# Latent attention with rotary keys: tiles of scores issued two ahead, values one behind, context tiles in one batch, one joint query product

## The diff under test

- The attention tiles of the context queries leave the loop: their eight score products, one maximum over all eight, eight exponentials, one inversion, one multiplication with a broadcast, eight transposes, two copies and eight value products are a batch ahead of it.
- The loop has 32 tiles of latent queries. Scores run two tiles ahead. For each tile there are value products of its own, five of 128 columns, issued one tile behind; they wait for the copies of that tile's transposes. Two sets of transposed tiles are kept (slots 52, 53) and two banks for outputs (6, 7).
- The copy of the first four pieces of a tile's transposes goes from ACT to DVE (L1759); ACT keeps the fifth. Normalisation remains on DVE, one tile ahead.
- The scale is folded into the query norm weights, and the maximum is written negated, so L1686 goes away.
- The 96 and the 32 columns of query weights are put side by side by POOL (four copies, semaphore `ml_uq`), so that one product of 128 columns gives plain, rotary and partner part. DVE reads the partner part from partitions 96 to 127 of the same bank.
- Value products (of `c_kv` with the weights) come before the key products, and the last copies waited for are those of the keys.

The diff, cut (declarations of slots and counts, and lines that only rename, are left out):

```diff
@@ gpsimd
+                pool.wait_ge(S("ml_sq"), at("ml_sq", l, 1))
+                pool.wait_ge(S("sw_in"), at("sw_in", l, 16))
+                for k in range(2):
+                    wide = W[:, ML_UQ[k] * T:ML_UQ[k] * T + MH * P].rearrange("p (h c) -> p h c", h=MH)
+                    for at_, n, col in ((W_UQ, QK, 0), (W_UQR, ROPE, QK)):
+                        part_ = sw[:, at_ + k * MH * n:at_ + (k + 1) * MH * n].rearrange("p (h c) -> p h c", h=MH)
+                        last = nc.gpsimd.tensor_copy(wide[:, :, col:col + n], part_)
+                last.then_inc(S("ml_uq"), 1)
@@ tensor
+                pe.wait_ge(S("ml_uq"), at("ml_uq", l, 1))
...
-                        mm(ps[0:QK, 2 * u, 0:LAT], w, cq[:, SEQ:T], start=(k == 0), stop=(k == 1))
-                        mm(ps[0:QK, 2 * u + 1, 0:SEQ], w, cq[:, 0:SEQ], start=(k == 0), stop=(k == 1))
-                        last = mm(ps[64:96, 4 + u, 0:LAT], wr, cq[:, SEQ:T], start=(k == 0), stop=(k == 1))
+                        mm(ps[:, 2 * u, 0:LAT], w, cq[:, SEQ:T], start=(k == 0), stop=(k == 1))
+                        last = mm(ps[:, 2 * u + 1, 0:SEQ], w, cq[:, 0:SEQ], start=(k == 0), stop=(k == 1))
...
+                def scores(n):
+                    h, j = divmod(n, ML_QT)
+                    if n >= 2:
+                        pe.wait_ge(S("ml_e"), at("ml_e", l, n))
+                    b, q0 = 2 * (n % 2), SEQ + j * P
+                    for hf in range(2):
+                        last = mm(ps[:, b + hf, 0:HALF], qt[0:QK, h, q0:q0 + P],
+                                  kt[0:QK, h, SEQ + hf * HALF:SEQ + (hf + 1) * HALF], start=True, stop=True)
+                    last.then_inc(S("ml_s"), 1)
+
+                def turn(n):
+                    pe.wait_ge(S("ml_no"), at("ml_no", l, n + 2))
+                    pe.wait_ge(S("ml_n"), at("ml_n", l, n + 1))
+                    pe.wait_ge(S("ml_pt"), at("ml_pt", l, n + 1))
+                    for k in range(5):
+                        last = pe.transpose(ps[:, 4 + k // 4, (k % 4) * P:(k % 4 + 1) * P],
+                                            slot(ML_P[n % 2])[:, k * P:(k + 1) * P], ident)
+                    last.then_inc(S("ml_t"), 1)
+
+                def values(n):
+                    h, j = divmod(n, ML_QT)
+                    pe.wait_ge(S("ml_n"), at("ml_n", l, n + 2))
+                    pe.wait_ge(S("ml_pt"), at("ml_pt", l, n + 2))
+                    if j == 0:
+                        pe.wait_ge(S("ml_of"), at("ml_of", l, max(h, 1)))
+                    r_ = slice(64 * (h % 2), 64 * (h % 2) + 64)
+                    for k in range(5):
+                        last = mm(ps[r_, 6 + h % 2, j * P:(j + 1) * P], values_of(1 + k, h),
+                                  slot(ML_PT[n % 2])[:, k * P:(k + 1) * P], start=(k == 0), stop=(k == 4))
+                    if j == ML_QT - 1:
+                        last.then_inc(S("ml_o"), 1)
...
+                for n in range(ML_TILES):
+                    if n + 2 < ML_TILES:
+                        scores(n + 2)
                     if n:
                         values(n - 1)
-                values(MH * NT - 1)
+                    turn(n)
+                values(ML_TILES - 1)
@@ scalar
+                for n in range(ML_TILES):
+                    sc.wait_ge(S("ml_t"), at("ml_t", l, n + 2))
+                    if n == 0:
+                        sc.wait_ge(S("ml_o"), at("ml_o", l, 1))
+                    copy(slot(ML_PT[n % 2])[:, 512:640], ps[:, 5, 0:P]).then_inc(S("ml_pt"), 1)
+                    if n + 2 < ML_TILES:
+                        exponent(n + 2)
@@ vector
-                    tt(tmp[:, 0:LAT], ps[64:96, 4 + u, 0:LAT], sin_, ALU.mult)
+                    tt(tmp[:, 0:LAT], ps[96:128, 2 * u, 0:LAT], sin_, ALU.mult)
...
-                        v.tensor_reduce(st8[:, s:s + 1], ps[:, b:b + 2, 0:HALF], AX.XY, ALU.max)
-                    ve.drain()
-                    ts(st8[:, s + 1:s + 2], st8[:, s:s + 1], -MLA_SCALE, None, ALU.mult).then_inc(S("ml_m"), 1)
...
+                    v.tensor_reduce(st8[:, s:s + 1], ps[:, b:b + 2, 0:HALF], AX.XY, ALU.max, negate=True
+                                    ).then_inc(S("ml_m"), 1)
...
+                for n in range(ML_TILES):
+                    h, j = divmod(n, ML_QT)
+                    if n + 2 < ML_TILES:
+                        maxima(n + 2)
+                    if n + 1 < ML_TILES:
+                        inverse_sum(n + 1)
+                    ve.wait_ge(S("ml_t"), at("ml_t", l, n + 2))
+                    cp(slot(ML_PT[n % 2])[:, 0:512], ps[:, 4, :]).then_inc(S("ml_n"), 1)
+                    if j == 0 and h:
+                        outputs(h - 1)
+                outputs(MH - 1)
```

195 lines of the change are left out of this document (91 added, 104 removed).

## What the kernel has to compute

```python
q = (rms_norm(c_q, q_norm_w) @ w_uq).reshape(B, L, 8, 64 + 32)      # 64 plain, 32 rotary columns per head
k_nope, v = mla_expand(rms_norm(c_kv, kv_norm_w), w_ukv)            # 64 and 64 columns per head
s = (einsum(q_nope, k_nope) + einsum(q_pe, k_pe)) * MLA_SCALE       # 96 ** -0.5
pr = softmax(s, axis=-1)
o = einsum('bhqk,bkhd->bqhd', pr, v)
```

## Where the time went without the edit

| | before |
|---|---|
| median of 3 runs | 4391.02 us (4386.44 to 4398.83) |
| profiled execution, its own time | 4392.76 us |
| its span (first to last instruction) | 4391.0 us |
| PE / DVE / ACT busy | 80% / 31% / 15% of the span |
| mean granted TensorE clock | 0.830 of full |
| chain that ended last | PE 77%, DVE 15%, ACT 3% |

### Profiler output for the unedited kernel

The page is one execution under the profiler, slowest core; times in us unless marked ns, Lnnn a source line. Parts: engine busy times, 40 slices in busy tenths (PEclk is TensorE's granted clock), DMA queues, the critical chain, the costliest instruction groups (busy, mean ns, idle before and its releaser), DMA issues.

```text
span 4391.0 us, 42778 instructions
## 1 busy us (share of the span) xinstructions
PE 3495.9 (80%) x18195; PEld 2470.1 (56%) x18195; DVE 1376.0 (31%) x2292; ACT 679.4 (15%) x1156; POOL 58.6 (1%) x78
## 2 busy tenths in 40 slices
PE   8795677658878869999796577647777769999995
PEld 3794433346656769987596443327666734444442
DVE  0216642353343342210324653254353320000002
ACT  1312122210010131110212213220000220000000
POOL 0000000000000000000000000000000010000000
PEclk9996576678877789999897677667676879999997
DMA  9210000002111011211021000000000139889985
GB/s 375 77 68 10 1 2 0 0 20 77 49 48 39 34 39 69 75 67 67 29 69 47 1 2 0 0 0 1 1 1 1 40 139 312 312 315 313 315 307 184
DMA packets 141401, 384.86 MB, mean 88 GB/s; under 512 B 6640, under 2 KB 12720, under 8 KB 126256
## 3 DMA queue, kind: packets, MB, share of 16 engines
q1 hardware_dynamic: 129184, 335.04, 21.8%
q0 software_dynamic: 10224, 37.23, 2.2%
q10 hardware_dynamic: 1824, 10.15, 0.6%
HBM read 356.01 MB, written 26.38 MB: 87 GB/s over the span
## 4 chain that ended last, share of the span: by engine, by line
PE 77%; DVE 15%; ACT 3%; DVEq 2%; issue 2%; DMA 1%; POOL 0%; ACTq 0%; POOLq 0%
PE ps L455 12%; PE ps L1016 11%; PE ps L459 6%; PE ps L1029 5%; PE ps L945 4%; PE ps L478 4%; PE ps L689 3%; PE ps L706 2%; PE ps L802 2%; PE ps L815 2%; PE ps L609 2%; PE ps L814 2%; PE ps L718 2%; DVE st L1684 1%; PE ps L515 1%
## 5 line engine op out<-in xcount | busy, mean ns | idle before, releaser
L455 PE MATMUL ps<-work_r,work_r 128*128 128x320 f32 x3328 | 520.8, 315 | 84.7 <-DVE work_r L1465 84.7
L455 PEld LDWEIGHTS ps<-work_r,work_r 128*128 128x128 f32 x3328 | 502.1, 192 | 86.6 <-ACT work_r L1094 44.3
L1094 ACT ACTIVATE work<-ps 128x512 f32<-128x512 f32 (+9 forms) x511 | 210.1, 443 | 1785.6 <-PE ps L832 328.5
L1016 PE MATMUL ps<-ring,work 128*128 128x512 f32 x1088 | 473.9, 594 | 0.0
L1016 PEld LDWEIGHTS ps<-ring,work 128*128 128x128 f32 x1088 | 206.0, 191 | 252.4 <-issue 252.4
L459 PE MATMUL ps<-work_r,work_r 128*128 128x320 f32 x1664 | 260.9, 309 | 0.0
L459 PEld LDWEIGHTS ps<-work_r,work_r 128*128 128x128 f32 x1664 | 248.3, 188 | 0.0
L1029 PE MATMUL ps<-ring,work 128*128 128x512 f32 x544 | 240.8, 595 | 6.3 <-DVE work L1992 6.3
L609 PE MATMUL ps<-work 64*128 64x128 f32 x1280 | 154.5, 409 | 82.5 <-DVE work L1613 60.7
L478 PE MATMUL ps<-ring,cs 128*2 128x256 f32 x768 | 184.0, 389 | 23.4 <-DMA const<-const_d 18.4
L945 PE MATMUL ps<-work,ring 128*128 128x320 f32 x704 | 192.0, 434 | 0.8 <-DVEq L1417 0.8
(11 more groups left out here) (325 smaller groups left out, 4318.7 us busy)
## 6 DMA issues: line engine op xcount, KB each, us to landing
ring<-stream_d SPq DMA_DIRECT2D x317, 1024.0 KB, 5.3
xs<-work POOLq DMA_DIRECT2D x17, 512.0 KB, 16.8
work<-xs POOLq DMA_DIRECT2D x17, 512.0 KB, 6.9
ys<-work POOLq DMA_DIRECT2D x17, 512.0 KB, 6.0
sw<-sw_d ACTq DMA_DIRECT2D x2, 2336.0 KB, 20.8
x<-x_in ACTq DMA_DIRECT2D x1, 2560.0 KB, 25.7
y<-x SPq DMA_DIRECT2D x5, 512.0 KB, 3.5
const<-const_d ACTq DMA_DIRECT2D x1, 1860.0 KB, 16.4
```

The lines of the kernel that those rows point to most:

```text
L455: mm(out, stat(hi, k), mov(x_, k, i), start=(k == 0 and x_ == 0), stop=False)
L1016: last = mm(ps[:, 2 * kind + g, :].rearrange("p (m c) -> p m c", m=4), cols(M_XT + b % 2 * D + k * P, P), expert_slot(n)[:, :, k % 4 * P:( ...
L1094: return act(dst, src, ACT.Copy)
```

## Forecast, written ahead of the run

The prediction took the PE-DVE hand-over in the attention loop, worsened by the low clock, as the bound. Gains 18 + 2.2 + 109.6 = 129.8 us a layer, 259.6 in all, gave 4392.8 - 259.6 = 4133 us, range 4112 to 4225.

## On the chip

New time over old: 0.9405, so faster.

| | before | changed |
|---|---|---|
| median of 4 runs each | 4391.94 us | 4130.40 us |
| lowest to highest | 4386.44 to 4398.83 | 4129.96 to 4132.99 |
| profiled execution: own time / span | 4392.76 / 4391.0 | 4132.99 / 4131.2 |
| mean granted TensorE clock | 0.830 | 0.853 |

The ratio of the times is 0.9405, with a 95% interval of 0.9389 to 0.9421: 261.5 us less. The forecast was 4133 us, in a range of 4112 to 4225.

A forecast was written before the change was run, and what follows sets the result against it.

The forecast's parts named there:

- The ring: Old tile loop: scores, maximum, normalisation and transposes follow each other between PE and DVE, one turn 4.27 us.
- Tile of 3.0 us at the high clock: Loop, PE's work per tile: scores 1.08, values 1.08, transposes 0.54, changing weight width over and back 0.30 us.
- DVE's 2.45 us: Loop, DVE's work per tile: maximum 0.82, inversion and drain 0.2, normalisation 0.56, copy 0.69, quarter output copy 0.17.
- The air of 0.2 us: Loop: DVE's copy of a tile's transposes, 0.9 us with signals, must finish within the 1.08 us of scores of n+3.
- rival 3: Loop: the copy misses its margin and PE and DVE take turns again, 4.27 us a tile, 4214 us; chance 0.09.
- rival 4: Loop: DVE's copy closes a ring through everything, 9.5 us a tile at the low clock, 4543 us; chance 0.03.
- Rival 1: Loop: the clock stays low, a tile takes 5.85 us, 4309 us in all; chance 0.08.
- Weight loads: Loop: ten loads a tile leave no visible mark; rival that they lie bare, 1.0 to 1.4 us a tile, 4210 us, chance 0.04.
- Context batch: Context tiles ahead of the loop: a chain mostly at the low clock, 16.3 us, with eight value products 5.0 of it.
- Loop: 32 latent tiles of 3.0 us, plus 3 for the low clock at the start and 1.9 for the tail: 100.9 us.
- Values before keys: Value and key products: value products first cover the rotary tail, 19.0 us become 16.8, gain 2.2 us a layer.
- Query products: Joined 128-column products, DVE setting about 2.2 us a head: 20.3 us against 38.2, gain 18 us a layer.

The follow-up runs named there:

- one_ahead: Changed kernel with scores, exponential and maximum one tile ahead instead of two, the next maximum still before the normalisation in DVE's list; 4154.59 us.
- wide_values: Changed kernel with the loop's value products taking both heads' weights, 128 columns instead of 64, and writing 128 rows; 4118.91 us.
- one_value_product: Changed kernel with only the last of five value products for each head of a loop tile; 4076.82 us (one run).
- key_copy_late: Changed kernel with GpSimd's copy of the keys waiting until DVE is done with the query products; 4123.46 us.
- separate_query_keys_first: Changed kernel with 96-wide and 32-wide query weights apart and key products before value products, both as in the kernel before; 4159.20 us.
- key_products_first: Changed kernel with key products before value products, as in the kernel before; 4124.50 us (one run).

## Looking back

### Why the prediction was right

**The ring, and what breaks it: right.** The kernel was bound by normalisation behind maximum. one_ahead brings the ring back, and exchanging two steps of DVE's list removes it, in the changed kernel and in the old one. The prediction gave the whole effect to the new order of the loop and didn't see that the place of one step, in the kernel before and nothing else changed, takes 76.8 of the 114.7 us off.

**Tile of 3.0 us at the high clock: right, 3.01.** So were its terms: 0.27 of the forecast 0.30 us for the change of width. DVE's 2.45 us was 2.30. The lower bound that the prediction gives a tile, "2.8 us (width changes free)", doesn't follow from its own terms: 1.08 + 1.08 + 0.54 is 2.70, and wide_values has 2.74. The air of 0.2 us before the copy of a tile was enough: PE waits on L1759 three times in the loop, 2.3 us in all. Hence rival 3, the new ring, did not come, nor did rival 4.

**The clock: right.** 1.00 away from the ends of the loop, 0.76 in the context batch, where PE is idle a third of the time. Rival 1 needed the clock to stay low. TensorE: Matmul & The Clock Gate, Part 4, of the Trainium skill would have made it likelier, since it leaves transposes out; in the loop 0.60 of 3.01 us are transposes and the clock held, and it held at 1.00 in one_value_product as well, where PE has gaps and transposes are a quarter of each turn. The rule made no difference here. That transposes count was not tested by itself; nearest comes the run of twenty transposes alone, behind which the clock rose.

**Weight loads: right.** Ten loads a tile, 1.06 us of them beside 1.31 us of products, and 128-wide ones as cheap. TensorE: Matmul & The Clock Gate, Part 3, of the Trainium skill says that weight loads overlap running matmuls only when the row group differs. The traces don't agree: here it never differs, and the loads lie beside the products.

**Context batch: mis-sized, 16.3 against 12.47 us.** The step "eight exponentials ... say 0.49 each" added the read of the sum to the exponential. In the timeline of the changed kernel the two overlap:

```profile
626.16 0.36 ACT L1270 ACTIVATE work<-ps,st 128x128 f32<-128x128 f32 x1
626.41 0.20 ACT L1270 ACTIVATION_READ_ACCUMULATOR work<-ps,st 128x1 f32 x1
626.50 0.36 ACT L1270 ACTIVATE work<-ps,st 128x128 f32<-128x128 f32 x1
...
633.04 1.98 PE L750 MATMUL ps<-work 128*64 128x128 f32 x16 [0.78 <-DVE work L1745]
```

One exponential takes 626.50 - 626.16 = 0.34 us, which is 1.2 us less for eight. The larger error is the value products: 0.62 us each was taken from the low clock, 5.0 in all, and the sixteen records took 1.98 us. The clock doesn't explain it, for it was the low one there, as forecast. This is how the eight transposes ahead of them stand in the timeline, and the granted clock under both:

```profile
630.29 1.97 PE L743 MATMUL ps<-const,work 128*128 128x128 f32 x8 [3.63 <-DVE work L1741]
630.30:634.90 4.60, 3.82 (x24) 3.13 (x24) 1.26 (x3) 0.60 (x1) 0.00 (x0) 0.50 0.00 0
```

Eight records of 128 columns took 1.97 us and sixteen of them 1.98, both at 0.50. In the trace the records of the value products start two at a time, 0.007 us apart, with 0.213 us from one pair to the next, which is the distance of single transposes. The two of a pair belong to neighbouring heads, whose outputs lie in opposite halves of the partitions. So two products ran beside each other, and the prediction, which named the alternating halves, had priced them one behind the other. No run tests whether the halves are the condition.

**Loop: 99.65 against 100.9**, within the terms for the rise of the clock and the tail. The clock rose at 639.1 us, 4.2 us into the loop.

**Values before keys: 16.8 / 17.0, forecast 16.8.** Right, though its terms, 2.23 + 0.87 - 1.1, give a gain of 2.0 and not the 2.2 that it counts. The wait it removes is worth up to 4 us when the clock falls with it.

**POOL's four copies: right.** They took 2.27 us (561.38 to 563.65) where about 1.8 were forecast, and stood wholly under PE's wait, 13.69 us as before.

**Query products: mis-sized, 20.3 against 24.1 and 22.5 us.** Of the signs that the prediction named, "query products in about 20 us" is the one that did not come. The forecast took 2.2 us for a head at DVE's pace, and that is right: in key_copy_late DVE's first instructions of two successive heads start at 595.01 and 597.26, 2.25 us apart. Missing was GpSimd's copy of the keys, which the prediction had named "its only work in the stage" and not laid beside DVE's list. It had been harmless: it ran while DVE waited 4.78 us for the first head. The joint product brought that head forward into it. That cost 2.7 us in layer 0, where the clock fell behind the wait, and 1.1 in layer 1, where it didn't. What is left, 21.4 against 20.3, was not taken apart; DVE's 2.25 us instead of 2.2 makes 0.4 of it.

**Sum.** The gains per layer were forecast as 18 + 2.2 + 109.6 = 129.8 us; measured in layer 0 14.1 + 2.2 + 114.7 = 131.0. The mechanism and the tile were foreseen; that the total is right to 3 us is partly luck, because a query part forecast 3.8 us too short and a context batch and loop forecast 5 us too long made up for each other.

### What to carry to other kernels

Before building a deeper pipeline, read the in-order list of the waiting engine and ask of each step whether it stands behind work that the other engine isn't waiting for; here one exchange gave 152 us, and a distance of two over one, with that exchange made, gave less than 3. An idle gap on TensorE has to be priced with the clock that it takes along, so a gap removed can be worth twice its length. When a step is brought forward, lay it beside whatever GpSimd and the others do at its new place, and where PE is the bound, look for unlike weight widths in its list.

### What the runs showed of the hardware

- A DVE instruction with both operands in SBUF, 0.68 us long, was held up by a GpSimd copy from SBUF to SBUF until shortly after its end: it took 0.99 us (separate_query_keys_first) to 2.94 (key_products_first), and ended 0.54 us after the copy each time. DVE instructions that read PSUM were not held up (0.69 us). SBUF — State Buffer, section "SBUF: two separate sides", of the Trainium skill says this: a DVE operation with two SBUF inputs and a GpSimd operation that reads SBUF share a port pair, the first gets it for its whole length, and the other waits. The traces agree, in every run in which the two met, always with the copy first.
- The same wait of 2.2 to 2.3 us on PE was followed by a granted clock of 0.50 in key_products_first and by 1.00 in the kernel before, and by 0.50 in one layer and 1.00 in the other of separate_query_keys_first. What decides it stays open; it makes two equal waits differ by a factor of two.
- TensorE's change between weights of 64 columns with one half of the output rows and weights of 128 columns costs 0.27 us a tile over and back (3.01 against 2.74), while computing the double width for nothing costs no visible time (1.12 us for ten records, against 1.24 with the change).
- Neighbouring products of 64-wide weights with outputs in opposite halves of the partitions ran two at a time: sixteen records of 128 columns in 1.98 us at a clock of 0.50, where eight transposes took 1.97.
